# Sample step of a hybrid recurrent trunk: stationary and moving operands of its state products exchanged

## What was changed

The sample step gets functions of its own. States become the moving operand, 128 columns at a time, and the keys and queries of one sequence and head (8 columns; for GLA and SSD two heads with 4 tokens each) the stationary one. The results stand in row groups of 32 partitions, one for each of four sequences, and are copied and transposed back. For the updates the 4 tokens of a sequence lie in a row group of their own, so that each sequence's update is a product over 4 rows, without masked copies; GDN's solve is applied a second time by sequence for that layout. ScalarE multiplies GDN's and GLA's states by their decays, VectorE those of SSD. The twelve products that spread the row sums over the partitions become two (`bx`). The order string alternates the three branches.

```diff
-SAMPLE_ORDER = "clclclglsgsglsglglglllllsllslslsgsgsgsggggggggg"
+SAMPLE_ORDER = "clclcl" + "gsl" * 10 + "glgg"
...
+        def group(b, rows=DEC_SEQ):
+            return slice(32 * (b % 4), 32 * (b % 4) + rows)
...
-                def through_states(h):
-
-                    for b in range(step.states):
-                        c = slice(h * n + b * DEC_SEQ, h * n + (b + 1) * DEC_SEQ)
-                        last = pe.matmul(ps[:, 3, 0:2 * HEADS * n].rearrange("p (e c) -> p e c", e=2)[:, :, c], s_of(h, b),
-                                         kqg[:, :, c], start=(h == 0 and b == 0), stop=False, skip_group_check=True)
-                    return last
...
+            def gdn_sample(step):
...
+                pe.wait_ge(g_["bx"], value(pe, step.layer + 1))
+                pe.wait_ge(both["rg"], further(pe, o + 1))
+                pe.matmul(ps[:, 2, 0:2 * HEADS * n], ones, bx[:, 0:2 * HEADS * n], start=True, stop=True).then_inc(g_["bc"], 1)
...
+                for b in range(DEC_BATCH):
+                    for h in range(HEADS):
+                        last = pe.matmul(ps[group(b, 8), 2 + b // 4, h * P:(h + 1) * P], kqs[:, h * 64 + b * 8:h * 64 + b * 8 + 8],
+                                         states[:, b, h * P:(h + 1) * P], start=True, stop=True)
+                last.then_inc(g_["sk"], 1)
...
+                for h in range(HEADS):
+                    for i in range(2):
+                        c = h % 2 * 256 + i * P
+                        last = pe.transpose(ps[:, 2 + h // 2, c:c + P], g_skq[:, i * 512 + h * P:i * 512 + (h + 1) * P], ident)
+                last.then_inc(g_["mp"], 1)
...
+                for b in range(DEC_BATCH):
+                    for h in range(HEADS):
+                        last = pe.matmul(ps[group(b), b // 4 * 2, h * P:(h + 1) * P],
+                                         xt[0:n, h * n + DEC_SEQ * b:h * n + DEC_SEQ * (b + 1)],
+                                         rr[0:n, h * P:(h + 1) * P], start=True, stop=True)
+                last.then_inc(g_["mp"], 1)
...
+                for b in range(DEC_BATCH):
+                    if b == 0:
+                        pe.wait_ge(g_["ma"], value(pe, step.layer * 4 + 4))
+                    elif b == 3:
+                        pe.wait_ge(g_["oc"], value(pe, o + 2))
+                    elif b >= 4:
+                        pe.wait_ge(g_["sa"], value(pe, step.layer * 7 + b - 3))
+                    for h in range(HEADS):
+                        last = pe.matmul(ps[:, b % 4, h * P:(h + 1) * P], kd_b[group(b), b // 4, h * P:(h + 1) * P],
+                                         u_b[group(b), b // 4, h * P:(h + 1) * P], start=True, stop=True)
                     last.then_inc(g_["su"], 1)
...
-                        pe.wait_ge(g_["ue"], value(pe, step.layer * HEADS + h + 1))
-                        for b in range(2):
-                            last = pe.matmul(ps[:, b, :], kd[0:n, h * P:(h + 1) * P], uexp[0:n, b * 512:(b + 1) * 512],
-                                             start=True, stop=True)
-                        last.then_inc(g_["su"], 1)
...
+            def gla_sample(step):
...
+                for b in range(DEC_BATCH):
+                    for g in range(2):
+                        c = b // 4 * 256 + g * P
+                        last = pe.matmul(ps[group(b, 8), 5, c:c + P], L["qe"][:, g * 64 + b * 8:g * 64 + b * 8 + 8],
+                                         gla_states[:, b // 2, b % 2, g * P:(g + 1) * P], start=True, stop=True)
+                last.then_inc(l_["mp"], 1)
...
                     for h in range(HEADS):
...
+                        r, g = slice(64 * (h % 2), 64 * (h % 2) + 64), h // 2
+                        last = pe.matmul(ps[r, 4 + b % 2, g * P:(g + 1) * P],
+                                         L["kb"][group(b), b // 4 * 256 + h * 64:b // 4 * 256 + (h + 1) * 64],
+                                         L["vb"][group(b), b // 4, h * P:(h + 1) * P], start=True, stop=True)
+                    last.then_inc(l_["su"], 1)
...
+            def ssd_sample(step):
...
+                for b in range(DEC_BATCH):
+                    for t in range(4):
+                        last = pe.matmul(ps[group(b, 8), 6 + b // 4, t * P:(t + 1) * P], S["ce"][:, t * 64 + b * 8:t * 64 + b * 8 + 8],
+                                         ssd_states[:, b, t * P:(t + 1) * P], start=True, stop=True)
+                last.then_inc(s_["mp"], 1)
...
+                    for g in range(2):
+                        last = pe.matmul(ps[:, 6 + b % 2, g * 256:(g + 1) * 256],
+                                         S["bb"][group(b), b // 4 * 256 + g * P:b // 4 * 256 + (g + 1) * P],
+                                         S["xb"][group(b), b // 4, g * 256:(g + 1) * 256], start=True, stop=True)
+                    last.then_inc(s_["su"], 1)
...
+                def decay(*of):
+                    for b in of:
+                        for h in range(HEADS):
+                            s, c = states[:, b, h * P:(h + 1) * P], h * n + DEC_SEQ * b + 3
+                            last = act.activation(s, s, ACT.Copy, scale=eg[:, c:c + 1])
+                        last.then_inc(g_["sm"], 1)
...
-                        dve.tensor_tensor(view(uexp[0:n, :], 8), over(uu[0:n, h * P:(h + 1) * P], 8),
-                                          each(cst[0:n, BMASK:BMASK + 8], P), MULT).then_inc(g_["ue"], 1)
-                        s = states[:, :, h * P:(h + 1) * P]
-                        dve.tensor_tensor(s, s, each(eg[:, h * n + 3:(h + 1) * n:4], P), MULT).then_inc(g_["sm"], 1)
...
+                for b in range(DEC_BATCH):
+                    dve.wait_ge(g_["su"], value(dve, step.update + b + 1))
+                    dve.wait_ge(g_["sm"], further(dve, step.layer * DEC_BATCH + b + 1))
+                    s = states[:, b, :]
+                    dve.tensor_tensor(s, s, ps[:, b % 4, :], ADD).then_inc(g_["s" if b == DEC_BATCH - 1 else "sa"], 1)
```

More of the change, by code:

```diff
@@ L568, in gdn @@
                 yield
-                def s_of(h, b):
-                    return gs[:, h * P:(h + 1) * P] if step.prompt else states[:, b, h * P:(h + 1) * P]
                 def through_state(bank, h, src):
                     c = slice(h * n, (h + 1) * n)
-                    return pe.matmul(ps[:, bank, c], s_of(h, 0), src[:, c], start=(h == 0), stop=(bank == 3),
+                    return pe.matmul(ps[:, bank, c], gs[:, h * P:(h + 1) * P], src[:, c], start=(h == 0), stop=(bank == 3),
                                      skip_group_check=True)
-                def through_states(h):
-                    for b in range(step.states):
-                        c = slice(h * n + b * DEC_SEQ, h * n + (b + 1) * DEC_SEQ)
-                        last = pe.matmul(ps[:, 3, 0:2 * HEADS * n].rearrange("p (e c) -> p e c", e=2)[:, :, c], s_of(h, b),
-                                         kqg[:, :, c], start=(h == 0 and b == 0), stop=False, skip_group_check=True)
-                    return last
[L588 to L607, removed]
                 pe.wait_ge(g_["x"], value(pe, step.level + 1))
@@ L614, in gdn @@
                 last.then_inc(g_["xtt"], 1)
-                if step.prompt:
-                    yield from value_of_keys()
+                pe.wait_ge(g_["s"], value(pe, o + 1))
+                pe.wait_ge(zeroed, further(pe, step.layer * 3 + 1))
+                pe.wait_ge(g_["kg"], further(pe, o + 1))
+                for h in range(HEADS):
+                    last = through_state(3, h, kg)
+                last.then_inc(g_["sk"], 1)
                 yield
@@ L629, in gdn @@
                     last.then_inc(g_["p"], 1)
-                    if l == 0 and step.prompt:
-                        turned()
+                    if l == 0:
+                        pe.wait_ge(g_["rt"], value(pe, o + 1))
+                        for h in range(HEADS):
+                            last = pe.transpose(ps[0:n, 3, h * P:(h + 1) * P], rt[:, h * n:(h + 1) * n], ident)
+                        last.then_inc(g_["rtt"], 1)
                     yield
@@ L644, in gdn @@
                     yield
[L645 to L649, removed]
                 pe.wait_ge(g_["r"], value(pe, o + 1))
@@ L655, in gdn @@
                 last.then_inc(g_["up"], 1)
[L656 to L662, removed]
+                for h in range(HEADS):
+                    through_state(2, h, qg)
                 pe.wait_ge(g_["u"], value(pe, o + 1))
                 for h in range(HEADS):
-                    last = pe.matmul(out[:, h * n:(h + 1) * n], uu[0:n, h * P:(h + 1) * P],
+                    last = pe.matmul(ps[:, 2, h * n:(h + 1) * n], uu[0:n, h * P:(h + 1) * P],
@@ L695, in gla @@
                 yield
[L696 to L706, removed]
+                gate_sums(step, L, tri, rev)
                 yield
@@ L720, in gla @@
                         pe.wait_ge(l_["kt"], further(pe, o + 1))
[L721 to L730, removed]
-                    yield
```

(194 more changed lines are left out.)

762 lines of the change are left out of this document (523 added, 239 removed).

## The program it belongs to

```python
# GDN: a triangular solve first, then reads of the state, then its update
u = sol[..., :GDN_DV] - einsum('bhik,bhkv->bhiv', sol[..., GDN_DV:], S)
o = einsum('bhik,bhkv->bhiv', qc * exp(G)[..., None], S) + einsum('bhij,bhjv->bhiv', att, u)
S = exp(G_last)[..., None] * S + einsum('bhjk,bhjv->bhkv', kc * exp(G_last - G)[..., None], u)
# GLA
o = einsum('bhik,bhkv->bhiv', qc * exp(Bc), S) + einsum('bhij,bhjv->bhiv', att, vc)
S = exp(B_last[:, :, 0, :])[..., None] * S + einsum('bhjk,bhjv->bhkv', kc * exp(B_last - Bc), vc)
# SSD
y = einsum('bhij,bhjp->bhip', att, xdt) + einsum('bhin,bhpn->bhip', cc * exp(A)[..., None], S)
S = exp(A_last)[..., None] * S + einsum('bhjp,bhjn->bhpn', xdt * exp(A_last - A)[..., None], bc)
```

## The kernel as it stood

| | |
|---|---|
| median of 3 runs | 3773.92 us (3773.37 to 3780.12) |
| profiled execution, own time | 3774.59 us |
| its span | 3772.8 us |
| TensorE busy | 3421.3 us (91%) |
| VectorE busy | 1311.7 us (35%) |
| ScalarE busy | 745.6 us (20%) |
| GpSimd busy | 1554.7 us (41%) |
| mean granted clock of TensorE | 0.934 |

### One profiled run, no edit

How to read it: one execution, slowest core, us unless ns; L and a number is a source line. 1 busy time by engine, 2 the same in 40 slices (tenths; PEclk the granted TensorE clock), 3 DMA queues, 4 the chain that set the end, 5 groups by cost and what they waited for, 6 DMA issues and landing times. The chain is left out here.

```text
span 3772.8 us, 68663 instructions
## 1 busy us (share of the span) xinstructions
PE 3421.3 (91%) x25494; PEld 3237.4 (86%) x25494; DVE 1311.7 (35%) x1895; ACT 745.6 (20%) x1228; POOL 1554.7 (41%) x948
## 2 busy tenths in 40 slices
PE   8999899887877998999889998998778789989997
PEld 7999799766747998999889997997666479989997
DVE  2220275366444222221022202764564442132201
ACT  2110222223103112110021102322331021121100
POOL 4555466200004653555445554662000046535553
PEclk9999999999758999999999999999996589999999
DMA  3222122000102331222132222320001123312221
GB/s 120 89 87 84 57 89 89 26 0 0 63 25 99 89 92 58 86 88 85 51 96 87 88 83 62 89 85 19 0 0 63 59 73 89 93 57 89 89 83 65
DMA packets 77405, 258.84 MB, mean 69 GB/s; under 512 B 8272, under 2 KB 10064, under 8 KB 76496
## 3 DMA queue, kind: packets, MB, share of 16 engines
q1 hardware_dynamic: 76976, 256.43, 22.0%
q10 hardware_dynamic: 288, 0.49, 0.0%
HBM read 242.31 MB, written 14.58 MB: 68 GB/s over the span
## 5 line engine op out<-in xcount | busy, mean ns | idle before, releaser
L391 POOL TENSOR_SCALAR wh<-raw 128x1024 fp32r<-128x1024 f32 (+2 forms) x472 | 485.6, 1029 | 2116.7 <-PE ps L430 1199.5
L393 POOL TENSOR_TENSOR wl<-raw,wh 128x1024 fp32r<-128x1024 f32 (+2 forms) x472 | 1069.2, 2265 | 71.9 <-POOL wh L391 3.6
L426 PE MATMUL ps<-hh,wh 128*128 128x272 f32 x4896 | 1021.6, 290 | 56.3 <-DVE hl L1256 42.1
L430 PE MATMUL ps<-hh,wl 128*128 128x272 f32 x4896 | 1013.9, 289 | 0.0
L428 PE MATMUL ps<-hl,wh 128*128 128x272 f32 x4896 | 1012.8, 289 | 0.0
L426 PEld LDWEIGHTS ps<-hh,wh 128*128 128x128 f32 x4896 | 769.0, 190 | 66.6 <-issue 65.9
L428 PEld LDWEIGHTS ps<-hl,wh 128*128 128x128 f32 x4896 | 772.8, 190 | 0.0
L430 PEld LDWEIGHTS ps<-hh,wl 128*128 128x128 f32 x4896 | 769.8, 190 | 0.0
L1292 DVE TENSOR_TENSOR prod<-sil,ps 128x544 f32<-128x544 f32 x88 | 63.5, 721 | 696.8 <-PE ps L430 696.8
L426 PE MATMUL ps<-ah,wh 128*128 128x272 f32 x1408 | 295.3, 291 | 0.0
L430 PE MATMUL ps<-ah,wl 128*128 128x272 f32 x1408 | 289.5, 288 | 0.0
(11 more groups left out here) (303 smaller groups left out, 3731.2 us busy)
## 6 DMA issues: line engine op xcount, KB each, us to landing
raw<-in_up SPq DMA_DIRECT2D x176, 512.0 KB, 3.6
raw<-in_win SPq DMA_DIRECT2D x80, 512.0 KB, 3.6
raw<-in_merge SPq DMA_DIRECT2D x96, 384.0 KB, 3.1
raw<-in_down SPq DMA_DIRECT2D x64, 512.0 KB, 3.5
raw<-in_down SPq DMA_DIRECT2D x32, 384.0 KB, 3.1
raw<-in_wout SPq DMA_DIRECT2D x16, 512.0 KB, 3.6
states<-in_in_gdn SPq DMA_DIRECT2D x2, 2048.0 KB, 8.3
proj<-in_in_ssd SPq DMA_DIRECT2D x2, 2048.0 KB, 15.6
```

The costliest lines, as they stand in the source:

```text
L391: pool.tensor_scalar(hi, src, 1.0, 1.0, MULT, MULT).then_inc(hi_done, 1)
L393: pool.tensor_tensor(lo, src, hi.bitcast(F32), SUB).then_inc(lo_done, 1)
L426: pe.matmul(out, wh[:, j % SPLIT, k, :], mh_[:, c], start=a, stop=False)
L430: last = pe.matmul(out, wl[:, j % SPLIT, k, :], mh_[:, c], start=False, stop=b)
```

## Measured

| | before | after |
|---|---|---|
| median | 3775.35 us (4 runs) | 3676.40 us (4 runs, 3675.64 to 3677.54) |
| profiled execution, own time | 3774.59 us | 3676.62 us |
| its span | 3772.8 us | 3674.7 us |
| mean granted clock | 0.934 | 0.952 |
| TensorE busy | 3421.3 us | 3349.8 us |

What follows compares the result with a forecast made beforehand. TensorE was taken to bound the sample step: opening 14 us, 38 at half clock, 38 at full, waits 10, making 100 us, 39 less. Two layers save 78 us: 3696 us, range 3655 to 3765.

Steps and rivals of the forecast that it cites:

- TensorE bounds the step: Sample step, once a layer, 139 us: TensorE bounds it, busy about 107 us, with little overlapping it.
- TensorE's work does not shrink: Changed sample step: reads 37.5 us, updates 45, solve 15, transposes 12, rest 18; about 128 us at half clock.
- a product of 128 moving columns at 0.47 us: Price at half clock for each such product in the sample step's reads and the delta rule's solve.
- Loads of states with few moving columns keep the clock low: Sample step before the change: loads of states with 4 moving columns keep the clock at 0.50.
- dense products of 128 moving columns let it rise: Such products hold 1.00 in the prompt step before; the new sample step streams them almost without a break.
- Two thirds of the work after the opening at the high clock: Sample step after its opening: 114 us become 38 at half and 38 at full clock.
- The opening stays at 14 us: Start of the sample step: unchanged at 14 us.
- Waits of 10 us between engines: Sample step: waits between engines add 10 us to the work at half and full clock.
- decays hidden on ScalarE: Sample step's updates: the decays overlap on ScalarE, with VectorE's masked copies and most of the alternation gone.
- A step of 100 us: Sample step in each layer: 100 us, 39 less than before.
- 78 us for two layers: Whole kernel: the sample steps of two layers save 78 us, giving 3696 us.
- The way to the slower side: Dependent small steps keep the clock at 0.50: 128 us plus 22 of waits, 150 a step, 3796 us; slower 0.11.

## Looking back

### Why the forecast came out, and which of its steps did not

The time fell from 3775 to 3676.4 us; the forecast was 3696 us, with 3655 to 3765. Main cause, as shown: the sample step fell from 139.2 to about 76 us in each of two layers, because small products that fall into alternating row or column groups of the array (the strips of 32 that `group(b)` picks) overlap on TensorE, and because with the states as the moving operand its clock rises. About 49 us of the 99 hang on the exchange of operands in the reads of the states: with the states stationary again in those three loops alone the kernel took 3725.6 us. And 54 us hang on products by sequence falling in alternating groups: with all of them in one group it took 3730.7 us. The two overlap, since the exchange is what gives the reads their groups, so they are not to be added. With one group for all the step was still 37 us shorter than before, 102.0 us; how much of that is the clock and how much the updates without masked copies was not separated.

- *TensorE bounds the step.* Right: in the changed step it is busy 63.8 of 75.9 us (before the change 114.0 of 139.2 us, not the 107 that the forecast read), ScalarE's 28 us with the new decays lie beside it, and longer products on TensorE alone (one group for all) lengthened the step by 26.1 us.
- *TensorE's work does not shrink: 128 us at the low clock, a product of 128 moving columns at 0.47 us.* This step failed. The price came from products that all stood in one group of the array. Products in different groups overlap: 64 records of the solve by sequence took 7.6 us, not 15, the reads of the SSD states 4.2 us at the high clock and 7.1 in one group. In full-clock terms (busy time by the step's mean clock, an estimate) the forecast's 128 us are 64; the changed step has 63.8 x 0.68 = 43, and with one group 91.9 x 0.68 = 62. So the forecast's total of products was about right and the overlap was missing; single terms of it were not, as the updates took about 36 us in one group, nearly all at the low clock, where the forecast had 45. That small operands are what makes them cheap is excluded for two loops: with 32 rows instead of 4 the SSD update took the same 2.08 us for 8 records. The Trainium skill, TensorE: Matmul & The Clock Gate, Part 3 (packing small matmuls by row and column tiling), says that products placed in different row and column strips of the array run concurrently; the two runs with and without alternating groups agree, here by 1.3 to 3.4 times.
- *Loads of states with few moving columns keep the clock low, dense products of 128 moving columns let it rise.* Right in kind for the reads: with the states stationary the clock stood at 0.50 from 1015 to 1045 us with TensorE busy 29.5 of these 30 us; with them moving it was 0.96 to 1.00 from 1020 to 1035 us. Not so for the solve by sequence and the updates behind it: their products have 128 or 256 moving columns too and came without a gap from 1040 to 1065 us, and they ran at 0.50.
- *Two thirds of the work after the opening at the high clock.* Too high. From 1015 us to the step's end 17 us passed at the high clock and 37 at the low one, so about half of the work (17 x 2 against 37). Why the clock fell was not shown. It fell at about 1037.4 us, in a wait of 1.08 us before the solve; with wider operands in the solve the same wait passed at 1.00 and the clock fell at about 1040.4 us, 2.5 us into the solve, and with one group for all there was no such wait and it fell about 1 us into the solve.
- *The opening stays at 14 us.* Counted to the first read of a state it took 23 us (25 before), part of it at the high clock.
- *Waits of 10 us between engines, decays hidden on ScalarE.* Near: TensorE idles 12.1 us in the step, the opening's waits included, where it idled 25.2. VectorE's adds to the GDN states waited for TensorE's products (9.9 us in both layers), not for ScalarE's decays.
- *A step of 100 us, 39 saved in each layer.* It was 76, 63 saved. Without the overlap the step measured 102.0 us, close to the forecast's 100, which had left the overlap out: TensorE was then busy 91.9 us and idle 10.1, for 90 and 10 in the forecast. Some of that is luck, as two errors go in opposite directions: the updates cost less than forecast, and the high clock covered about half of the work there too, not two thirds.
- *78 us for two layers, and nothing else changes.* The forecast left out that the diff makes the tile of constants 32 bytes longer and so moves every tile of activations behind it. Of the 126 us that the two steps saved, 27.9 us came back in the untouched stages. The kernel before the change with that longer tile and nothing else took 3799.9 us instead of 3778.4, and the changed kernel with its activations back at the old addresses 3652.7 us. The total came near the forecast partly by luck: the two omissions, 48 us more saved in the steps and 28 us lost elsewhere, point in opposite directions.
- *The way to the slower side,* the clock at 0.50 throughout with waits and 3796 us, did not come about.

What is not shown is how the remaining gain divides between the updates without masked copies, the decays on ScalarE, the fewer spreading products and the new order of stages.

### What to carry to other kernels

Where one operand has few columns, try it as the stationary one and stream the large one: the reads took 11.4 us a layer so, and 32.4 us with the large operand stationary. The exchange alone makes no record cheaper at equal clock; it paid here because the clock rose (20.1 us with all products in one group) and because few stationary columns fit into groups that overlap (11.4 us). Lay small products out so that neighbours fall into different row or column groups, and price them by a row that alternates groups, not by one that repeats a group. After any change of a tile's size, compare the count of dense products over an equal stretch of an untouched stage; an address shift can take back a fifth of the gain.

### What the runs showed of the hardware that was not expected

A shift of the activations by 32 bytes slowed the dense products of 272 columns by 0.65% (1998 records in 250 us against 2011), worth 21 to 25 us of the kernel; a shift of 64 bytes cost as much (1994 records), and the old addresses restored 2011. What makes the old addresses good is open.

How often the group changes seems to matter: GLA's reads, which change group after two products, took 1.08 us for 32 records (0.034 us each), SSD's of the same shape at the same clock, which change after four, 4.16 us for 64 (0.065 us each), and with one group for all they cost 0.115 and 0.11 us. No run changed the order alone.

With 32 stationary columns instead of 4 in the solve by sequence (and 32 rows instead of 4 in SSD's update) the clock stayed at 1.00 up to 1040 us instead of falling at about 1037.4 us, and the step took 74.1 us instead of 75.9, in one profile. In the changed kernel TensorE was busy without a gap from 1040 to 1065 us and had 0.50 throughout.
